# A hybrid attention and gated-linear-attention block: the own pair's gate chain next to last, projections one tile further ahead

**Profile.** How to read it: one execution, slowest core, us unless ns; L and a number is a source line. 1 busy time by engine, 2 the same in 40 slices (tenths; PEclk the granted TensorE clock), 3 DMA queues, 4 the chain that set the end, 5 groups by cost and what they waited for, 6 DMA issues and landing times.

```text
span 232.5 us, 4898 instructions; the slowest of 8 cores (231.0 to 232.5 us)
## 1 busy us (share of the span) xinstructions
PE 213.7 (92%) x1452; PEld 194.5 (84%) x1452; DVE 164.8 (71%) x291; ACT 145.4 (63%) x297; POOL 66.1 (28%) x103
## 2 busy tenths in 40 slices
PE   3788597979999999999999999999999999999990
PEld 3678587979999999998889989989986777888890
DVE  4574156887998897987879594479996949756532
ACT  2587273668887785866755454467659994973421
POOL 4002434535466465635000000400001135250110
PEclk9999797999999999999999999999999999999998
DMA  4999997049785853351220558534742322576022
GB/s 80 297 325 315 343 292 199 3 144 283 197 264 197 272 171 112 102 214 50 85 97 20 191 154 162 200 96 172 128 154 90 107 76 60 173 202 203 0 90 90
DMA packets 13161, 37.24 MB, mean 160 GB/s; under 512 B 1352, under 2 KB 4304, under 8 KB 13136
## 3 DMA queue, kind: packets, MB, share of 16 engines
q1 hardware_dynamic: 12304, 35.91, 50.4%
q10 hardware_dynamic: 832, 1.03, 2.0%
HBM read 35.87 MB, written 1.06 MB: 159 GB/s over the span
## 4 chain that ended last, share of the span: by engine, by line
PE 77%; DMA 9%; issue 4%; DVE 3%; ACT 3%; POOL 2%; SPq 1%; POOLq 0%; ACTq 0%; DVEq 0%
PE acc L1547 25%; PE m_bank L1526 15%; PE acc L1478 11%; PE acc L1657 5%; DMA x_raw<-w_kr 4%; DMA xt_raw<-xt 3%; PE m_bank L1591 2%; PE m_bank L1478 2%; DMA x_raw<-x 2%; PE m_bank L1574 2%; PE m_bank L1674 2%; PE sfx L1693 2%; PE sfx L1722 1%; PE acc L1722 1%; PE g_bank L1556 1%
## 5 line engine op out<-in xcount | busy, mean ns | idle before, releaser
L1547 PE MATMUL acc<-w_slot,xt_own 128*128 128x512 f32 x192 | 47.7, 398 | 0.0
L1526 PE MATMUL m_bank<-kw_s,x_s 128*128 128x256 f32 x336 | 43.7, 285 | 0.3 <-DVE kw_s L1131 0.3
L1526 PEld LDWEIGHTS m_bank<-kw_s,x_s 128*128 128x128 f32 x336 | 41.4, 191 | 0.9 <-issue 0.8
L1547 PEld LDWEIGHTS acc<-w_slot,xt_own 128*128 128x128 f32 x192 | 35.0, 188 | 8.0 <-issue 0.8
L436 DVE SCALAR_TENSOR_TENSOR w_slot<-w_raw,const,w_slot 128x512 fp32r<-128x512 f32 x48 | 34.7, 769 | 5.7 <-ACT w_slot L426 5.7
L426 ACT ACTIVATE w_slot<-w_raw,const 128x512 fp32r<-128x512 f32 x46 | 30.3, 719 | 11.1 <-DMA w_raw<-w_groups 11.1
L1478 PE MATMUL acc<-wkr,xt_s 128*128 128x272 f32 x240 | 32.6, 291 | 0.3 <-DVE xt_s L1046 0.3
L1478 PEld LDWEIGHTS acc<-wkr,xt_s 128*128 128x128 f32 x240 | 30.9, 189 | 0.5 <-issue 0.5
L575 POOL TENSOR_SCALAR ms<-ss 128x1 f32<-128x1 f32 x16 | 7.1, 443 | 43.7 <-ACT junk L716 43.5
L1046 DVE TENSOR_TENSOR xt_s<-xt_raw,xt_s 128x1024 fp32r<-128x1024 f32 x13 | 15.9, 1220 | 4.7 <-ACT xt_s L703 4.3
L716 ACT ACTIVATE junk<-x_raw 128x1024 bf16<-128x1024 f32 x16 | 16.8, 1049 | 3.0 <-DMA x_raw<-x 2.9
(11 more groups left out here) (195 smaller groups left out, 355.8 us busy)
## 6 DMA issues: line engine op xcount, KB each, us to landing
w_raw<-w_groups SPq DMA_DIRECT2D x28, 512.0 KB, 4.2
x_raw<-x SPq DMA_DIRECT2D x16, 512.0 KB, 4.9
xt_raw<-xt SPq DMA_DIRECT2D x14, 512.0 KB, 6.5
xt_raw<-xt_first SPq DMA_DIRECT2D x4, 256.0 KB, 8.1
bias<-bias_lines SPq DMA_DIRECT2D x1, 1024.0 KB, 12.2
y_flat<-x SPq DMA_DIRECT2D x1, 1024.0 KB, 9.9
out<-probs_t SPq DMA_DIRECT2D x2, 320.0 KB, 2.4
w_raw<-w_kr ACTq DMA_DIRECT2D x2, 272.0 KB, 6.9
```

The costliest lines, as they stand in the source:

```text
L1526: last = nc.tensor.matmul(m_bank[kt // 2][:, kt % 2 * GKW:kt % 2 * GKW + GKW], x_s[:, s, a, kt * P:(kt + 1) * P], kw_s[:, w, s, :], start= ...
L1547: last = nc.tensor.matmul(acc[b][:, :], src, w_home(g)[:, w, kt, :], start=(kt == 0 and n == 0), stop=(kt == KT - 1 and n == 2))
```

**Starting point.**

| | us |
|---|---|
| time, median of 3 runs | 235.57 (235.5 to 235.65) |
| profiled execution, its own time | 234.97 |
| its span, slowest core (of 231.0 to 232.5) | 232.5 |
| PE busy | 213.7 (92%) |
| DVE busy | 164.8 (71%) |
| ACT busy | 145.4 (63%) |
| POOL busy | 66.1 (28%) |

**Reference program.**

```python
def rmsnorm(x, gain):
    return x * lax.rsqrt(jnp.mean(x * x, axis=-1, keepdims=True) + EPS) * gain

# SEQ 2048, D_MODEL 1024, 8 attention heads (2 key/value heads) of 64, window and block 128,
# 4 GLA heads (keys 64, values 128), gate rank 16, GLA chunk 64
def hybrid_layer(x, norm_gain, w_in, w_gate_up, b_gate, rel_bias, sinks, gla_norm_gain, w_out):
    h = rmsnorm(x, norm_gain)
    q_a, k_a, v_a, z_a, q_g, k_g, v_g, z_g, r_g = jnp.split(h @ w_in, idx, axis=-1)
    attn = sliding_window_attention(q_a, k_a, v_a, sinks, rel_bias) * jax.nn.silu(z_a)
    gk = jax.nn.log_sigmoid(r_g @ w_gate_up + b_gate) / GLA_GATE_NORMALIZER      # 16
    o = gla_chunked(q_g, k_g, v_g, gk)
    gla = rmsnorm(o, gla_norm_gain).reshape(B, S, GLA_WIDTH) * jax.nn.silu(z_g)
    return x + jnp.concatenate([attn, gla], axis=-1) @ w_out

def gla_chunked(q, k, v, g):          # by chunks of 64 tokens
    b = jnp.cumsum(gc, axis=2)
    b_last = b[:, :, -1]
    q_dec, k_dec = qc * jnp.exp(b), kc * jnp.exp(-b)
    k_to_end = kc * jnp.exp(b_last[:, :, None] - b)
    A = jnp.where(causal, jnp.einsum("bnihd,bnjhd->bnhij", q_dec, k_dec), 0.0)
    kv_upd = jnp.einsum("bnjhd,bnjhv->bnhdv", k_to_end, vc)
    # scan over chunks: o = q_dec @ state + A @ v; state = exp(b_last) * state + kv_upd

def reference(...):                   # one layer, then the last norm
    return rmsnorm(hybrid_layer(x, ...), final_norm_gain)
```

**Modification.** The own pair's squares, loads and gate chain leave the start of the loop: its ranks and gates are made between pair 6 and pair 7 (TURNS), from tokens loaded again into a place of their own (x_own). TensorE does tiles 3, 4 and half of 5 in front of pair 1's r_transposes, and tiles 6, 7 and 8 (before: up to 7) in front of the first state product; in each later step of the loop it is one tile further ahead as well. The projected keys have three buffers for pairs in place of two. x transposed of tiles 5 and 7 has its rounded part from ScalarE in place of VectorE. Half of the value projection v0 stands in front of the last pair's state products, and the own decays are made after the last pair's weighted keys. The counts that the engines wait for follow the new order.

```diff
+TURNS = [1, 2, 3, 4, 5, 6, 0, 7]
+SQUARES = [2, 3, 4, 5, 6, 7, 8, 9, 0, 10, 11, 12, 13, 1, 14, 15]
+def turn(q):
+    return TURNS.index(q)
+def squared(i):
+    return SQUARES.index(i) + 1
+def ranked(i):
+    return [2 * q + s for q in TURNS for s in range(2)].index(i) + 1
+def x_use(i):
+    return (i - 2) // 4 + 1
...
-            kx = s1("kx", [P, 2, 2, KR])
+            kx = s1("kx", [P, 3, 2, KR])
...
                 def load_x(i):
-                    if i in (2, 3):
-                        sp.wait_ge(w_lo, split_count(G_KR, 2 * i + 1))
-                    if i >= 4:
-                        sp.wait_ge(ss_ready, i - 3)
+                    if i in (4, 5):
+                        sp.wait_ge(w_lo, split_count(G_KR, 2 * i - 3))
                     if i >= 6:
+                        sp.wait_ge(ss_ready, squared(i - 4))
                         sp.wait_ge(x_lo, i - 5)
                     sp.dma_start(x_raw[:, i % 4], x[i]).then_inc(x_loaded[i % 4], 16)
+                def load_x_own(i):
+                    if i:
+                        sp.wait_ge(ss_ready, squared(0))
+                    sp.dma_start(x_own[:], x[i]).then_inc(x_own_loaded, 16)
                 def load_w(g, kt):
                     n = w_piece(g, kt)
...
                 load_w_keys(sp, 4)
                 load_xt_halves(1)
                 load_xt(2)
-                load_x(0)
                 load_xt(3)
-                load_x(1)
+                load_x(2)
+                load_xt(4)
+                load_x(3)
                 sp.dma_start(up_raw[:], up).then_inc(up_loaded, 16)
-                load_xt(4)
-                load_x(2)
                 load_xt(5)
-                load_x(3)
+                load_xt(6)
+                load_xt(7)
+                load_x(4)
+                load_x(5)
                 for q in range(PAIRS):
-                    if 2 * q + 6 < STEPS:
+                    if q in (1, 4):
+                        load_x_own(q // 4)
+                    if q >= 1 and 2 * q + 6 < STEPS:
                         load_xt(2 * q + 6)
-                    if q == 0:
-                        load_x(4)
-                        load_x(5)
-                    if q == 0:
-                        load_xt(7)
                     for g, kt in LOADS[q]:
                         load_w(g, kt)
...
                         ALU.mult).then_inc(r_ready, 1)
                 pool.wait_ge(ident_set, 6)
-                for q in range(PAIRS):
-                    for i in (2 * q, 2 * q + 1):
-                        rstd_step(i)
+                pool.wait_ge(const_loaded, 16)
+                nc.gpsimd.tensor_scalar(nsink[:], sink, -1.0, None, ALU.mult).then_inc(nsink_set, 1)
+                rstd_step(2)
+                rstd_step(3)
+                rank_scale(2)
+                rank_scale(3)
+                for i in SQUARES[2:]:
+                    rstd_step(i)
+                    if i >= 2:
                         rank_scale(i)
-                    if q == 0:
-                        pool.wait_ge(const_loaded, 16)
-                        nc.gpsimd.tensor_scalar(nsink[:], sink, -1.0, None, ALU.mult).then_inc(nsink_set, 1)
+                    elif i == 1:
+                        rank_scale(0)
+                        rank_scale(1)
                 def mask_scores(t):
...
                 def keys_out(i):
                     act.wait_ge(kr_filled, i + 1)
-                    if i >= 6:
-                        act.wait_ge(kw_lo, 2 * (i // 2) - 4)
-                        act.wait_ge(r_ready, i - 3)
+                    if i >= 8:
+                        act.wait_ge(kw_lo, 2 * (i // 2) - 6)
+                        act.wait_ge(r_ready, ranked(i - 6))
                     nc.scalar.activation(kr_home(i), kr_bank(i)[:, 0:KR], ACT.Copy).then_inc(kr_moved, 1)
...
+                def ranks_hi(q):
+                    act.wait_ge(rt_filled, turn(q) + 1)
+                    if turn(q) >= 1:
+                        act.wait_ge(gate_filled, turn(q))
+                    nc.scalar.activation(r_t[:], g_bank[:, 0:2 * P], ACT.Copy).then_inc(rt_hi, 1)
+                def own_decays_exp():
+                    act.wait_ge(fsum_ready, 2)
+                    nc.scalar.activation(fexp[:], fsum[:], ACT.Exp, scale=1.0 / GATE_NORM).then_inc(fexp_ready, 1)
+                    act.wait_ge(b_mid, 1)
+                    nc.scalar.activation(e_up[:].rearrange("p j t i -> p j (t i)"), b_own[:, :, 0:PAIR], ACT.Exp,
+                                         scale=1.0 / GATE_NORM)
+                    nc.scalar.activation(e_dn[:].rearrange("p j t i -> p j (t i)"), b_own[:, :, 0:PAIR], ACT.Exp,
+                                         scale=-1.0 / GATE_NORM).then_inc(decay_ready, 1)
...
+                def ranks_lo(q):
+                    dve.wait_ge(rt_hi, turn(q) + 1)
+                    nc.vector.tensor_tensor(r_t[32:64, :], g_bank[32:64, 0:2 * P], r_t[32:64, :].bitcast(F32),
+                                            ALU.subtract).then_inc(rt_lo, 1)
+                def own_scan():
+                    dve.wait_ge(ls_ready, turn(0) + 1)
+                    nc.vector.tensor_tensor_scan(b_own[:].rearrange("p j u -> p (j u)"), chunk_mask[:],
+                                                 ls[:].rearrange("p j u -> p (j u)"), 0.0, ALU.mult, ALU.add)\
+                        .then_inc(scanned, 1)
...
+        OWN_SQUARES = (3, 5)
...
                 def log_gate(q):
-                    act.wait_ge(gate_filled, q + 1)
-                    if q >= 1:
-                        act.wait_ge(ls_ready, q)
+                    n = turn(q)
+                    act.wait_ge(gate_filled, n + 1)
+                    if n >= 1:
+                        act.wait_ge(ls_ready, n)
                     nc.scalar.activation(l_abs[:], g_bank[:, :], ACT.Abs).then_inc(l_ready, 1)
-                    act.wait_ge(l_ready, 3 * q + 1)
+                    act.wait_ge(l_ready, 3 * n + 1)
                     nc.scalar.activation(l_abs[:], l_abs[:], ACT.Exp, scale=-1.0).then_inc(l_ready, 1)
-                    if q == 0:
-                        square_x(3)
-                    elif q == 2:
-                        keys_out(6)
-                    act.wait_ge(l_ready, 3 * q + 2)
+                    act.wait_ge(l_ready, 3 * n + 2)
                     nc.scalar.activation(l_abs[:], l_abs[:], ACT.Ln, bias=1.0).then_inc(l_ready, 1)
...
-                square_x(0)
                 xt_part_hi(3)
-                square_x(1)
+                keys_out(0)
+                square_x(2)
+                xt_part_hi(4)
+                keys_out(1)
+                square_x(3)
+                keys_out(2)
                 act.wait_ge(up_loaded, 16)
                 nc.scalar.activation(up_s[:], up_raw[:], ACT.Copy).then_inc(up_hi, 1)
-                xt_part_hi(4)
-                keys_out(0)
-                keys_out(1)
+                keys_out(3)
+                xt_part_hi(5)
+                keys_out(4)
+                xt_part_hi(6)
+                ranks_hi(1)
+                x_part_hi(3)
+                keys_out(5)
+                xt_part_hi(7)
+                log_gate(1)
+                keys_out(6)
+                xt_part_hi(8)
+                square_x(4)
+                keys_out(7)
+                square_x(5)
                 def key_decays(q):
...
                         nc.scalar.activation(e_w[:, s], sfx[:, s * GKW:(s + 1) * GKW], ACT.Exp,
                                              scale=1.0 / GATE_NORM).then_inc(e_ready, 1)
-                for q in range(PAIRS):
-                    if q >= 2:
-                        key_decays(q - 1)
-                    if q == 2:
-                        x_part_hi(3)
-                    for g, kt in PIECES[q]:
+                for q in range(2, PAIRS):
+                    key_decays(q - 1)
+                    if q == PAIRS - 1:
+                        log_gate(0)
+                    for g, kt in PIECES[q][0:1] if q == PAIRS - 1 else PIECES[q]:
                         split_hi(act, g, range(kt, kt + 2))
-                    if 2 < q < PAIRS - 1:
+                    if q < PAIRS - 1:
                         square_x(2 * q + 2)
-                    if q >= 2 and 2 * q + 4 < STEPS:
-                        xt_part_hi(2 * q + 4)
-                    act.wait_ge(rt_filled, q + 1)
-                    if q >= 1:
-                        act.wait_ge(gate_filled, q)
-                    nc.scalar.activation(r_t[:], g_bank[:, 0:2 * P], ACT.Copy).then_inc(rt_hi, 1)
-                    if q == PAIRS - 1:
-                        own_keys_scale()
-                        act.wait_ge(fsum_ready, 2)
-                        nc.scalar.activation(fexp[:], fsum[:], ACT.Exp, scale=1.0 / GATE_NORM).then_inc(fexp_ready, 1)
-                        act.wait_ge(b_mid, 1)
-                        nc.scalar.activation(e_up[:].rearrange("p j t i -> p j (t i)"), b_own[:, :, 0:PAIR], ACT.Exp,
```

(214 more changed lines are left out.)

60 lines of the change are left out of this document (29 added, 31 removed).

**Outcome.** The kernel now needs 4.8% more time.

| | before | after |
|---|---|---|
| median of 4 runs, us | 235.61 (235.5 to 258.35) | 246.67 (245.77 to 248.97) |
| ratio, 95% interval | 1 | 1.0478 (1.0429 to 1.0526) |
| span of the eight cores in the profiled execution | 231.0 to 232.5 | 238.1 to 245.0 |
| their mean | 231.8 | 241.8 |
| TensorE (PE) busy, slowest core | 213.7 | 216.9 |

The account below looks back on a forecast made before the run. TensorE was taken to set the time, with only losses before 50 us recoverable: at most 10.8 us, less about 2 us waiting, perhaps 1 us slow matmuls and 1 us for earlier tiles, left about 7 us: 228.5 us, range 225.5 to 232.5.

Parts of the forecast that it names:

- late in the loop there is room, so the own chain costs under 1 us: Late in the loop, ScalarE busy 3.42 us of 120 to 130 us, so the moved own chain should cost under 1 us.
- TensorE is full from 60 us on: In the stretch changed, TensorE is full from 60 us on, so only what is lost before 50 us can be gained.
- the three stops for the scaled gate ranks (r_s): Before 50 us, TensorE waited 3.53, 2.01 and 1.21 us in front of r_transposes for GpSimd's r_s; 6.75 us to be saved.
- the new stop of 2 us for the weighted keys in front of the first state product: After decay_transposes(1), only 3 matmuls of tile 8 precede the state product needing kw_s: about 2 us of new waiting.
- 1 us for tiles that are needed earlier: From 20 to 40 us, DMA nearly full and ScalarE and VectorE splitting in strict order: earlier tiles cost 1 us more.
- the 4.1 us of slow matmuls to be saved: Matmuls slowed behind the r_s waits: 1.4 + 1.4, about 0.9 on the following 36 and 39, 0.4 on two gates.
- the 10.8 us that I put down as the most to be had: Upper limit of the early gain: 6.75 us of r_s waits plus some 4.1 us of slow matmuls.
- The way to the other side that I named: xt tiles 5 to 8 late, TensorE stopping for each, late own chain holding scores, slow clock: 237 us; chance of slower 0.09.

**Why the prediction was wrong.**

I forecast 228.5 us and a gain of 7 us; measured were 246.67 us after 235.61, 1.0478 times (1.0429 to 1.0526). Stops here are times in which TensorE stood idle, and means are of the eight cores.

**The main cause is the end of the loop over the pairs.** The change puts the last pair's decay transposes behind the whole of the second own key, value and query projection and behind the halo's product, and the own decays' exponentials in front of the query weights' splits. On ScalarE those splits stand behind both, and each next piece of weights is loaded only when a piece has been split. So the first query split came 6.7 us in front of the keys' transposes' due time in place of 16.1 us, and TensorE stopped for 4.3 to 5.2 us on every core (mean 4.9). The stretch behind, with the same work, took 96.0 us in place of 93.9, as the query product's first matmuls ran slowly: some 7 us of a mean span that grew by 10.0. Slow means that the same matmuls took longer: the 96 of the query product 12.93 us in place of 11.75. With the exponentials behind the query splits, the halo's keys taken out in front of them and the decay transposes in front of the halo's product, the stops from there on fell from 5.1 to 0.3 us, and on cores 0 to 3 the mean span stood 3.7 us over the kernel before, against 9.3 us for the changed kernel on another chip. So the end holds 5.6 us of the loss by these cores, which had nearly the same granted clock on both chips (0.96 and 0.97); over all eight cores it is 2.5 against 9.2 us.

**The step that failed: late in the loop there is room, so the own chain costs under 1 us.** It rested on ScalarE's busy time, 3.42 us of 10 between 120 and 130 us. But ScalarE was idle there because its next instructions waited, 2.24 us for the decay transposes and 4.45 us for a piece of weights to land, and an instruction put in front of others in its queue moves all of them, however idle the engine. What the runs showed in place of under 1 us are the 4.9 us of stop and 2.1 us of slow matmuls behind it, and 5.6 us given back when the order was mended. With the own exponentials alone put behind the query splits, the stop fell from 4.9 to 3.0 us: so much of it hangs on the own chain. The rest went only with the last pair's decay transposes and the halo's keys moved too. The move of these transposes behind the projection and the halo's product is part of the change and stood in no term of the forecast. The two were not tested apart in this place, except that with the halo's keys alone taken out in front of the query splits the stop moved into the query product (3.1 us). A busy share says nothing about where a chain of split, free buffer, load and split begins. The Trainium skill's "TensorE: Matmul & The Clock Gate" (Architectural detail) says that ScalarE and VectorE take their queues strictly in order; the trace agrees: the query splits began at 137.39 us, behind exponentials that waited 2.29 us, and with the exponentials put behind them the first split followed the last key decays at once.

**Missed: the middle.** The prediction held that TensorE is full from 60 us on, so that only what is lost before 50 us is to be had; that overlooked that a full TensorE has also everything to lose. Stops from the first state product to the keys' transposes grew from 0.5 to 3.8 us in the mean. Two of them (0.8 and 1.1 us) came from the own squares, 1.24 us of ScalarE in front of the key decays' exponentials: with the squares behind the weight splits, these two stops were gone, though smaller ones, up to 0.4 and 0.7 us, stood at the next gates. Two more, 0.6 us at the last pair but one's weighted keys and 1.0 us at the last pair's gates, stand around the own gate chain in its new place. They stayed in every kernel in which the chain stood there, and no run tested their cause. With the end mended, moving the squares and pair 1's decays together took another 4.8 us off the mean span of cores 0 to 3; most of it came from pair 1's decays, as in the profiled executions the first state product began 4.1 us earlier and the stops behind it fell only from 4.3 to 3.5 us.

**Right: the three stops for the scaled gate ranks (r_s).** They went, 6.75 us on the slowest core, and TensorE was busy 9.60 us from 20 to 30 us at a clock of 1.00, in place of 6.47 us at 0.83.

**Right: the new stop of 2 us for the weighted keys in front of the first state product.** It measured 2.19 to 2.20 us on all eight cores; with pair 1's decay chain in front of tile 8 it was gone.

**Mis-sized: 1 us for tiles that are needed earlier.** TensorE waited for tile 8 between 0.4 and 5.3 us by core, 2.6 us in the mean. On the slowest core its load was issued at 29.53 us behind 2 MB of other loads and landed at 40.01 us. Loaded in front of these, the tile came in time and the first state product began at 43.5 us in place of 47.8; but with pair 1's decays and the own exponentials moved as well, TensorE stopped up to 5.57 us one step later for x of tile 6. With the end and the middle mended and 1.5 MB of other loads put behind the needed ones, the stop for tile 8 was at most 0.5 us, and yet the mean span fell by only 0.2 us: TensorE was busy 9.51 to 10.00 us of 10 from 30 to 40 us, at a granted clock down to 0.81. So loads cost what the stops show, and are not shown to bound the stretch once these are gone.

**Failed with it: the 4.1 us of slow matmuls to be saved.** The low clock followed the stops to where they went: 21 matmuls behind the stop for tile 8 took 4.17 us where 2.79 is usual, at a granted clock of 0.83 from 40 to 50 us, and TensorE's busy time rose by 3.2 us in place of falling. Of the 10.8 us that I put down as the most to be had, the first state product's start shows nothing: 47.8 us in the mean after 47.4, with one tile more and the own gates fewer in front of it. With the end and the middle mended the order comes out at 1.1 us of mean span under the kernel before on cores 0 to 3, and at the same slowest of these four cores (235.8 and 235.5 us); a gain in the time is not shown.

**The way to the other side that I named** (late tiles, the own chain held back, 237 us) had the right parts and a small share of their weight: 1.4 us over before in place of 11.1. The own chain held not the scores but the query weights.

**Open:** the time is that of the slowest core, and the cores drew apart, from 1.5 us between fastest and slowest to 6.9 us. They differ in when early loads land, but with these loads thinned out, cores 0 to 3 alone were still 5.7 us apart. What decides which core gets its loads late was not found. The kernels with the end mended ran on another chip than the changed one, so the 5.6 us of the end are as good as the two chips' cores 0 to 3 are comparable; the stops, 5.1 against 0.3 us, do not hang on that. The 3.5 us of stops left in the middle are not explained.

**What to carry to other kernels.**

Before moving work into an engine's idle time, look at what stands behind it in that engine's queue, and count how far in front of its consumer the next load-and-split chain starts: 16.1 us stood there before and 6.7 after, and 13.2 us, with the halo's keys taken out first, left stops of 0.3 us. Judge a stretch that is full by its slack and not by its busy share. And when a stop is taken away in a stretch with many loads, expect the next one: two single edits that each brought the first state product over 4 us forward ended together in a stop of up to 5.6 us a step later.

**What the runs showed of the hardware that I had not expected.**

In these runs the cores of one program drew apart as its early stretch became fuller: spans 1.5 us apart before, 6.9 us after the change, over 10 us in the kernel with tile 8's load and pair 1's decays brought forward (230.1 to 240.7 us in one execution, 228.9 to 243.2 in the profiled one), by when x of tile 6 landed (ScalarE waited 1.95 us for it on one core, 7.70 us on another). In the changed kernel, stops that come from engines alone were equal on all eight cores within 0.1 us: 2.19 to 2.20 us, 1.08 to 1.09 us. The stops for tile 8, which differed by core (0.4 to 5.3 us), went when its load was issued earlier; the equal one of 2.2 us went with an edit of the instruction order alone.

The chips differed in the clock that they granted to full cores. On the chips of the kernel before and of the changed one, nearly every window of 10 us in which TensorE was busy throughout had a granted clock of 1.00. On the chip of the last kernels this held late in the loop, but not early: in the kernel with the end, the middle and the loads mended, cores 4 to 7 were busy 10.00 us of 10 from 30 to 40 us and were granted 0.81; from 80 to 90 us they were granted 1.00.
